# Reordered VectorE adds, column scaling and operand sums at the block ends of a fp32 decoder layer

## The diff under test

At the end of an even block VectorE adds M3 and M7 before it scales any column of the next block; it then scales the first four K tiles of the columns, and GpSimd the last four (all eight were VectorE's). The splits of the first four K tiles of `h`, high and low, move behind later chunks. At the end of an odd block M7's add moves ahead of all four low parts of the MLP operand. The sums S1 and S3 are made in two halves of 256 tokens, the first half while the block still ends. In the MLP's up-projection the adds of M3 and, from the fourth chunk on, of M2 are made one and two or more steps later.

```diff
-S_SUM_ORDER, S_ORDER, S_LOW_ORDER = (S1, S3, S2, S4), (S1, S3, S2, S4, A22), (S1, S2, S3, S4, A22)
+S_SUM_ORDER = ((S1, 0), (S3, 0), (S1, 1), (S3, 1), (S2, 1), (S4, 1))
+S_ORDER, S_LOW_ORDER = (S1, S3, S2, S4, A22), (S1, S2, S3, S4, A22)
...
@@ GpSimd, mixers(n)
-                for t in range(TILES):
+                for t in range(2):
+                    rsqrt("middle", n, t)
+                if n % 2 == 0:
+                    pool.wait_ge(*columns_scaled.at(n, KG - 1))
+                    scale_columns(n + 1, range(KG, KD))
+                for t in range(2, TILES):
                     rsqrt("middle", n, t)
...
@@ ScalarE, mixers(n)
                 if n % 2:
-                    for p in range(4):
+                    for p in range(2):
                         even_high_part(p)
                 next_chunk(c_out + 8)
-                if n % 2 == 0:
-                    for k in range(KG):
-                        next_h_high(k)
                 next_chunk(c_out + 9)
+                if n % 2:
+                    for p in range(2, 4):
+                        even_high_part(p)
...
                 else:
+                    for k in range(KG):
+                        next_h_high(k)
                     for piece in range(PIECES):
                         split_hi_piece(n + 1, 0, piece)
...
@@ VectorE, mixers(n)
                 next_chunk(c_out + 8)
+                add_product("M3")
+                next_chunk(c_out + 9)
+                add_product("M7")
+                for t in range(2):
+                    norm_ms(t)
                 if n % 2:
-                    for p in range(2):
+                    for p in range(4):
                         even_low_part(p)
                 else:
                     for k in range(KG):
-                        scale_column(n + 1, k)
-                add_product("M3")
-                next_chunk(c_out + 9)
-                if n % 2:
-                    for p in range(2, 4):
-                        even_low_part(p)
-                else:
-                    for k in range(KG):
-                        next_h_low(k)
-                for t in range(2):
-                    norm_ms(t)
-                add_product("M7")
-                if n % 2 == 0:
-                    for k in range(KG, KD):
                         scale_column(n + 1, k)
                 next_chunk(c_end - 2)
...
-                    for t in range(2, TILES):
-                        norm_ms(t)
+                    norm_ms(2)
+                    h_sum(m, S1, 0)
+                    norm_ms(3)
...
                     up_sum(m, 2, T1, T3)
+                    h_sum(m, S3, 0)
                 else:
-                    for piece in range(PIECES):
-                        split_lo_piece(n + 1, 0, piece)
+                    split_lo_piece(n + 1, 0, 0)
+                    for k in range(KG):
+                        next_h_low(k)
+                    split_lo_piece(n + 1, 0, 1)
                     add_product("M4", (0,))
...
@@ VectorE, mlp(m)
-                s_sums(S1)
+                h_sum(m, S1, 1)
                 up_low(m, 5)
-                s_sums(S3)
+                h_sum(m, S3, 1)
...
-                    if name in ("M2", "M7", "M3"):
-                        add_part(c, name)
+                    if name == "M7":
+                        add_part(c, "M7")
+                    elif name == "M4":
+                        add_part(c, "M3")
+                    elif name == "M5" and c >= FIRST_UPS:
+                        add_part(c, "M2")
```

More of the change, by code:

```diff
@@ L1349, in diagonals, with scale_columns @@
                                             ALU.mult).then_inc(diag_ready.sem, 1)
-            def scale_columns(m, b):
-                pool.wait_ge(*mlp_read(m, ("rows", b)))
-                for k in range(KD):
+            def scale_columns(b, ks):
+                for k in ks:
                     if k % 2 == 0:
@@ L1455, in mlp @@
                         if b == 2:
-                            scale_columns(m, 2)
+                            pool.wait_ge(*mlp_read(m, ("rows", 2)))
+                            scale_columns(2, range(KD))
                 for t in range(2 * TILES):
@@ L1957, in s_high @@
                     else:
-                        act.wait_ge(*s_sum_ready.at(m, S_SUM_ORDER.index(e)))
+                        act.wait_ge(*s_sum_ready.at(m, S_SUM_ORDER.index((e, 1))))
                     nc.scalar.activation(up_operand[e][0], s_sum[e], ACT.Copy).then_inc(s_hi_ready.sem, 1)
@@ L2785, in up_low_and_sums, with h_sum @@
                     up_sum(m, c, T2, T4)
+            def h_sum(m, e, half=None):
+                at = slice(0, BLOCK) if half is None else slice(half * HALF, (half + 1) * HALF)
+                a11, a12, a21, a22, s1 = (w[:, :, at] for w in (columns_early[:, 0:KG, :], columns_early[:, KG:KD, :], a21_sum,
+                                                               a22_sum, s1_sum))
+                to, a, b, op = {S1: (s1, a21, a22, ALU.add), S3: (a21, a11, a21, ALU.subtract),
+                                S2: (a11, a22, a21, ALU.subtract), S4: (a12, a12, a11, ALU.subtract)}[e]
+                if e == S1:
+                    for g in range(KD // 2):
+                        dve.wait_ge(*read(2 * m + 1, ("hT", half, g)))
+                elif e == S3:
+                    dve.wait_ge(*even_low.at(m, 3))
+                    dve.wait_ge(*s_sum_ready.at(m, S_SUM_ORDER.index((S1, half))))
+                elif e == S2:
+                    dve.wait_ge(*s_sum_ready.at(m, S_SUM_ORDER.index((S3, 1))))
+                else:
+                    dve.wait_ge(*s_sum_ready.at(m, S_SUM_ORDER.index((S2, 1))))
+                nc.vector.tensor_tensor(to, a, b, op).then_inc(s_sum_ready.sem, 1)
             def mlp(m):
                 enter(mlp_phase(m))
[L2790 to L2807, removed]
                 def s_low(e):
@@ L2812, in s_low @@
                     behind = {S2: S4, A22: S2}.get(e, e)
-                    dve.wait_ge(*s_sum_ready.at(m, S_SUM_ORDER.index(behind)))
+                    dve.wait_ge(*s_sum_ready.at(m, S_SUM_ORDER.index((behind, 1))))
                     high, lower = up_operand[e]
@@ L2883, in mlp @@
                 add_part(2, "M2")
-                s_sums(S2)
+                h_sum(m, S2)
                 up_sum(m, 2, T2, T4)
                 up_low(m, 8)
-                s_sums(S4)
+                h_sum(m, S4)
                 up_low(m, 9)
```

## The computation

```python
h = rms_norm(x, norm_mix)
m = rms_norm(mem, norm_mem)
y_mix, xq = gla_branch(h, gla_w_in, gla_w_gate2, gla_b_gate, gla_out_gain)
y_mem = memory_cross_attention(xq, m, w_kv)
x = x + concatenate([y_mix, y_mem], axis=-1) @ w_out        # (2048 x 1536) @ (1536 x 1024)
u = relu(rms_norm(x, norm_mlp) @ w_up)                      # (2048 x 1024) @ (1024 x 4096)
x = x + (u * u) @ w_down                                    # (2048 x 4096) @ (4096 x 1024)
return rms_norm(x, final_norm)
```

## Where the time went without the edit

| what | value |
|---|---|
| median of 3 runs | 2425.45 us |
| the profiled execution: its time, its span | 2425.92 us, 2424.1 us |
| TensorE busy | 2380.5 us (98%) |
| VectorE busy | 1597.0 us (66%) |
| ScalarE busy | 1153.6 us (48%) |
| GpSimd busy | 283.5 us (12%) |
| chain that ended last | PE 85%, DVE 8%, ACT 3%, DMA 2%, issue 2% |
| mean granted TensorE clock | 0.996 |
| granted clock, 309 to 318 us (end of block 0) | 0.81, TensorE busy 4.62 of 9.00 us |
| granted clock, 596 to 604 us (end of block 1) | 0.79, TensorE busy 4.44 of 8.00 us |

### One profiled run, no edit

One profiled execution on the slowest core, in us unless ns is written; L12 is line 12 of the kernel. 1 busy time (PEld: TensorE's weight loads), 2 busy tenths in 40 slices (PEclk: granted clock), 3 DMA queues, 4 the chain that ended last, 5 costly groups with the idle time before them and its releaser, 6 DMA issues.

```text
span 2424.1 us, 29962 instructions
## 1 busy us (share of the span) xinstructions
PE 2380.5 (98%) x11004; PEld 1982.5 (82%) x11004; DVE 1597.0 (66%) x2404; ACT 1153.6 (48%) x1922; POOL 283.5 (12%) x309
## 2 busy tenths in 40 slices
PE   9999999999999999999999999999999999999998
PEld 8888878887788778888888887888877888888887
DVE  5678846778887774546546769467787655654545
ACT  5545554345654444443534345533465545533333
POOL 0043200331000000003000431013200000000001
PEclk9999999999999999999999999999999999999999
DMA  9875566536399878675544726654453444585553
GB/s 339 329 268 183 207 229 232 214 134 225 109 314 312 288 241 323 269 259 193 186 178 165 252 88 217 228 205 175 156 200 113 174 155 149 188 330 203 187 195 139
DMA packets 212864, 518.35 MB, mean 214 GB/s; under 512 B 12432, under 2 KB 104976, under 8 KB 188144
## 3 DMA queue, kind: packets, MB, share of 16 engines
q1 hardware_dynamic: 212288, 516.36, 58.9%
q10 hardware_dynamic: 432, 0.07, 0.0%
HBM read 377.98 MB, written 138.41 MB: 213 GB/s over the span
## 4 chain that ended last, share of the span: by engine, by line
PE 85%; DVE 8%; ACT 3%; DMA 2%; issue 2%; POOL 0%; DVEq 0%; ACTq 0%; SPq 0%
PE banks L2998 25%; PE banks L2999 24%; PE banks L3000 24%; PE banks L3209 3%; DVE w_lo L2157 2%; DMA raw<-in_w_out 1%; PE banks L3181 1%; PE banks L3249 1%; PE banks L3255 1%; PE banks L3158 1%; PE banks L3233 1%; DVE w_lo L2775 1%; DVE raw L2769 1%; PE banks L3047 1%; ACT u L1985 1%
## 5 line engine op out<-in xcount | busy, mean ns | idle before, releaser
L2998 PE MATMUL banks<-h_hi,w_hi 128*128 128x512 f32 x896 | 357.0, 398 | 8.6 <-DVE gain_fin L2822 3.0
L2998 PE MATMUL banks<-w_hi,u_hi 128*128 128x512 f32 x896 | 349.5, 390 | 1.1 <-DVE u_lo L2851 1.1
L3000 PE MATMUL banks<-h_hi,w_lo 128*128 128x512 f32 x896 | 349.2, 390 | 0.0
L2999 PE MATMUL banks<-h_lo,w_hi 128*128 128x512 f32 x896 | 348.9, 389 | 0.0
L3000 PE MATMUL banks<-w_hi,u_lo 128*128 128x512 f32 x896 | 348.6, 389 | 0.0
L2999 PE MATMUL banks<-w_lo,u_hi 128*128 128x512 f32 x896 | 348.6, 389 | 0.0
L2845 DVE TENSOR_TENSOR w_lo<-raw,w_hi 128x1024 fp32r<-128x1024 f32 x112 | 140.4, 1254 | 205.3 <-ACT w_hi L2000 205.3
L2000 ACT ACTIVATE w_hi<-raw 128x1024 fp32r<-128x1024 f32 x112 | 118.5, 1058 | 295.2 <-PE banks L2998 256.0
L2998 PEld LDWEIGHTS banks<-h_hi,w_hi 128*128 128x128 f32 x896 | 168.3, 188 | 46.2 <-ACT w_hi L1947 8.4
L2998 PE MATMUL banks<-s_hi,w_hi 128*128 128x512 f32 x512 | 200.3, 391 | 5.0 <-DVE s_lo L2815 4.0
L3000 PE MATMUL banks<-s_hi,w_lo 128*128 128x512 f32 x512 | 199.9, 390 | 0.0
(11 more groups left out here) (334 smaller groups left out, 4706.7 us busy)
## 6 DMA issues: line engine op xcount, KB each, us to landing
u_raw<-u_kept SPq DMA_DIRECT2D x56, 1024.0 KB, 7.1
u_kept<-u SPq DMA_DIRECT2D x32, 1024.0 KB, 4.5
raw<-w_mix SPq DMA_DIRECT2D x32, 1024.0 KB, 4.7
raw<-in_w_up SPq DMA_DIRECT2D x30, 1024.0 KB, 5.5
w_hi<-w_in_hi SPq DMA_DIRECT2D x29, 1024.0 KB, 4.8
w_lo<-w_in_lo SPq DMA_DIRECT2D x29, 1024.0 KB, 7.5
u_kept<-u SPq DMA_DIRECT2D x32, 768.0 KB, 3.3
raw<-in_w_down SPq DMA_DIRECT2D x24, 1024.0 KB, 5.6
```

The lines of the kernel that those rows point to most:

```text
L2998: after_chunk(pe.matmul(to, left[0], right[0], start=start, stop=False, skip_group_check=goes_on))
L2999: pe.matmul(to, left[0], right[1], start=False, stop=False, skip_group_check=goes_on)
L3000: return pe.matmul(to, left[1], right[0], start=False, stop=stop, skip_group_check=goes_on)
```

## On the chip

New time over old: 1.0045, so close to no change.

The changed kernel takes 2437.36 us (median of 6 runs, 2435.46 to 2438.21) against 2426.15 us for the kernel before in the same comparison (6 runs, 2424.85 to 2427.98). The ratio is 1.0045, 95% interval 1.0034 to 1.0055: 11 us slower, where 18 us faster was forecast.

A forecast was written before the change was run, and what follows sets the result against it. TensorE, busy 98% of the span, was taken as the bound. Terms of 12 + 4 + 3.5 + 4 = 23.5 us were cut to 18 us for returning waits, giving 2407 us, range 2400 to 2417.

The forecast's parts named there:

- M7's add first: Block ends: bank 2 is free before M7's second half ends, so nearly all of M4's wait goes in blocks 0 and 2.
- The moved column scales and low parts then fit before the next block starts.: Ends of blocks 0 and 2: TensorE has some 8 us of M4; its first products use only the first four K tiles.
- The 12 us counted for blocks 0 and 2: Ends of blocks 0 and 2: M4's waits and the lower clock after them nearly all go, about 6 us each.
- 4 of 6.0 us: Up-projection: later adds of M3 and M2 spare VectorE waits, M7's add comes sooner; 4 of 6.0 us won.
- I count 2 us won in each: Ends of blocks 1 and 3: waits of 3.6 and 2.9 us, but transposes would wait some 2.7 us; 2 us won each.
- Halving the sums S1 and S3, to win 3.5 of 4.0 us: Path to the first sum operand: halving takes about one half of 2.29 us from it twice; 3.5 of 4.0 us.
- The rival: Block ends: GpSimd's scaling and VectorE's packed list open 6 us waits per block, with clock dips; 2431 us; slower had 0.03.

## Looking back

### Why the prediction was wrong

The prediction was 18 us faster (2407 us); the kernel became 11 us slower (ratio 1.0045, 1.0034 to 1.0055). The main cause is that four other placements in the same change, all in the order of VectorE's fixed list or in what runs beside it, cost more than M7's earlier add gained. In order of size, as the time won by undoing each alone in the changed kernel: the column scaling given to GpSimd (9.4 us), M2's later add in the up-projection (7.1 us), the low parts ahead of the row scalings in odd blocks (5.5 us), and the low parts of `h` between the two weight splits (4.2 us). The last two are close enough to each other that their order is open. With all four undone or moved, and M7's add kept early, the kernel takes 2410.12 us against 2426.94 us before.

- **M7's add first.** The prediction said that M4 (the product that starts once VectorE has added M7 out of its bank) would lose its four waits (15.1 us) and most of the lower clock after them, about 6 us in each even block. This was right: M4 of block 0 starts 5.4 us earlier (308.14 instead of 313.57 us, 0.9 us of it won further ahead), the granted clock over 309 to 318 us is 1.00 instead of 0.81, and TensorE gained 6.2 us by 309.96 us. No wait for M7's add is left.

- **"The moved column scales and low parts then fit before the next block starts."** This step failed, twice over. First, the prediction put no price on GpSimd working beside VectorE. In the changed kernel GpSimd multiplies four K tiles for 7.80 us right beside VectorE, and there two row scalings take 3.49 instead of 1.41 us, a weight split 2.29 instead of 1.22 us, four low parts 3.73 instead of 2.73 us: 4.2 us more on the path. With the scaling back on VectorE these durations are short again and the wait is 4.17 us less. The kernel before had shown it: GpSimd scaled block 2's columns in the first MLP from 1118.46 us on, and VectorE's 128x1024 subtractions took 2.3 us in that stretch and 1.21 us after it. The group's mean on the page, 1254 ns, hides this.

  GpSimd's first multiply there, most of it with VectorE idle, took 1.29 us; later ones took 2.27 to 2.30 us. From start to start the two engines keep step, each with one instruction in some 2.24 us. That is what taking turns by whole instructions gives: 1.14 us from start to start for the subtraction alone, and about 1.1 us for the multiply, an estimate by difference. A recorded duration then holds the turn of the other engine too. The Trainium skill, "SBUF — State Buffer", section "SBUF: two separate sides", says that GpSimd and VectorE share a pair of ports, which VectorE takes in a 2-port mode or with two SBUF inputs, and that one instruction holds it whole. The trace agrees for the two-input subtractions; whether the row scaling, which has one SBUF input, was in such a mode no row shows.

  Second, TensorE's first products of a block were taken to need only the first four K tiles. They also wait for both halves of the next weights, and the change put the four low parts of `h` between the two low splits. Moving them behind both splits won 4.2 us. Together TensorE idled 6.93 us at the start of blocks 1 and 3, with a lower clock after it, where no wait was forecast: in block 0 the 6.2 us won at M4 were followed by 8.8 us lost (6.8 in the wait, 2.0 in slower matmuls). The 12 us counted for blocks 0 and 2 became a loss of 5.6 us.

- **"4 of 6.0 us" won in the up-projection.** This step failed too, in its sign: 7.7 us were lost there. The prediction held that later adds of M3 and M2 would spare VectorE a wait and bring M7's add sooner. VectorE's idle 2.44 us for M2 was harmless: behind it VectorE waited another 1.74 us for ScalarE's weight split, and only from that split does the path to M7's add run. The later place puts 0.60 us into that path; M4's wait on the bank that M7 leaves rose from 1.0 to 1.6 us in six cases, and TensorE fell behind by a further 0.3 us per chunk in the second MLP, where no such wait had been. The reordering alone on the kernel before cost 8.4 us (2435.20 us). In the changed kernel putting M2's add back won 7.1 us (2430.29 us), and with M3's add still late the waits were as in the kernel before.

- **Odd blocks, "I count 2 us won in each".** The new wait of the transposes, for row scalings that stand behind four low parts, was foreseen at 2.7 us and measured at 2.54 us. Blocks 1 and 3 together came out 1.5 us shorter, not 4. What the sum lacked is the lower clock behind this wait: granted 0.72 over 606 to 612 us, some 1.5 us of slower matmuls in block 1. Moving two of the four low parts behind the row scalings cut the wait to 0.27 us and won 5.5 us.

- **Halving the sums S1 and S3, to win 3.5 of 4.0 us.** Nothing came of it: the waits for `s_lo` are 3.9 us after. VectorE does reach its next item earlier, but that item is the add of a product of chunk 2, for which it then waits 2.28 us instead of 0.58 us before it may form S2. The waited-for low part is S2's (it reads `columns_early`), not the first one. So the step took the wrong low part for the one that TensorE waits for. This is read from the two traces and was not tried by itself.

- **The rival** named GpSimd's scaling and VectorE's packed list as the way to 2431 us, with waits of 6 us per block, and "slower" had 3%. It came so in blocks 0 and 2 (6.93 us each). None of the rows that the prediction uses shows both engines at work on large tiles.

### What to carry to other kernels

Before work is moved out of an engine's idle time, look at what the engine does right behind it. If it waits again there for longer than the work takes, the work was free, and in its new place it may not be. Before work is given to GpSimd, find a stretch where GpSimd and VectorE already run together and take VectorE's durations from there, not from the mean. Where a change wins time at one point of a fixed list, follow the list with the earlier start times to the next product, and check each operand that it needs: the gain is what is left there. If that product now waits, count the lower clock behind the wait too.

### What the runs showed of the hardware

- A 128x1024 fp32 subtraction on VectorE takes 1.22 us with GpSimd quiet and 2.29 us beside a GpSimd multiply; a 128x1024 `TENSOR_SCALAR` with one SBUF input takes 0.75 and up to 1.79 us. Each stretched instruction loses 1.0 to 1.1 us, whatever its own length. That is about the 1.1 us that a multiply takes of each 2.24 us in the first MLP (2.24 less the subtraction's own 1.14, an estimate).
- GpSimd's 128x512 fp32 multiply took 1.29 us where VectorE was idle for most of it, and 1.72 to 2.24 us (median 1.98) beside VectorE's work at the end of block 0; VectorE's takes 0.68 us. The Trainium skill, "GPSIMD Engine Reference", section "Elementwise — side-by-side cycle accounting", gives 4497 against 2293 ns for an add of 2048 elements, a ratio of 1.96. The 1.29 us agree with it (ratio 1.9); beside VectorE's own work the ratio is 2.9, since the duration holds the other engine's turn.
- The lower clock (half of 2.4 GHz) follows TensorE's longer waits, but not each in the same measure. A wait of 6.9 us was followed by a mean clock of 0.91 over 300 to 340 us in the changed kernel and of 0.87 in the one that differed only in the up-projection, which had not begun there. In the 25 us behind this wait TensorE fell back by 2.0 us against the kernel before in the first, and by 2.8 us in the second; in block 3 it was 2.3 and 2.9 us. So one such wait can cost 0.6 to 0.8 us more or less in kernels whose code is the same around it.
